# Small expert items on unsplit fp32 weights, two 64-column products side by side

### Which function is being tuned?

```python
def swiglu(x, w_gate, w_up, w_down):
    return (jax.nn.silu(x @ w_gate) * (x @ w_up)) @ w_down

def moe_swiglu(x, router_w, w_gate, w_up, w_down):
    ...
    gates = jnp.sum(jax.nn.one_hot(top_idx, N_EXPERTS) * top_w[..., None], axis=1)
    y = jnp.zeros_like(xf)
    for e in range(N_EXPERTS):
        y = y + gates[:, e:e + 1] * swiglu(xf, w_gate[e], w_up[e], w_down[e])
    return y.reshape(b, t, d)
```

### Which lines change?

Small items no longer use split weights. TensorE reads the landed fp32 block itself, with 64 token columns as stationary operand, and each k tile takes two such products, one for either half of the step's features, written to partitions 0 to 63 and 64 to 127 of the same bank. SiLU and the product with up are taken on these rows, which are transposed and copied once. The rows of the down weights are loaded in consecutive pairs, and `tile_of` picks the matching features. The large items keep their three products; their counters of split blocks count large items only, and their first six blocks' high parts no longer wait for the small item's blocks.

```diff
+        def tile_of(rows, n):
+            return rows[:, 256 * (n // 2):256 * (n // 2) + 256].rearrange("t (p j) -> t p j", j=2)[:, :, n % 2]
...
+        HALVES = (slice(0, SMALL), slice(SMALL, 2 * SMALL))
+        def small_gate(s):
+            return P[:, s % 2, 0:WIDTHS[s] // 2]
+        def small_up(s):
+            return P[:, 2 + s % 2, 0:WIDTHS[s] // 2]
+        def small_turned(s):
+            return P[:, (6, 7, 6, 5)[s], 0:WIDTHS[s] // 2]
...
-                      .rearrange("e (p j) m -> e p j m", p=128) for s in range(STEPS)]
+                      .rearrange("e (q p j) m -> e q p j m", p=128, j=2) for s in range(STEPS)]
...
-                            load(d_unit(s - 1) + q, w_down[s - 1][e, :, 2 * q:2 * q + 2, :], 2)
+                            load(d_unit(s - 1) + q, w_down[s - 1][e, q], 2)
...
+                if k < HI and after_small:
+                    act.wait_ge(unit_used, nth(i, PER_ITEM, u - HI + 1 - PER_ITEM))
+                else:
+                    act.wait_ge(unit_used, nth(i, PER_ITEM, u - HI + 1))
...
+            def small(i, whole):                                   # ScalarE
+                turn_high(after_item(i, -1), STEPS - 1)
+                xe_small(i)
+                finish(after_item(i, -1), False)
+                for s in range(STEPS):
+                    used(i, u_unit(s) - 1)
+                    act.wait_ge(h_ready, nth(i, STEPS, s))
+                    act.activation(silu[:, 0:WIDTHS[s] // 2], small_gate(s), ACT.Silu).then_inc(silu_ready, 1)
+                    if s == 0:
+                        sel_turned(i)
+                    else:
+                        small_turn_copy(i, s - 1)
...
+            def small(i, before, whole):                           # VectorE
+                turn_low(before, STEPS - 1)
+                finish_add(after_item(i, -1))
+                for s in range(STEPS):
+                    n = WIDTHS[s] // 2
+                    dve.wait_ge(unit_used, nth(i, PER_ITEM, U_MOE + u_unit(s) + n_units(s)))
+                    dve.wait_ge(silu_ready, nth(i, STEPS, s + 1))
+                    dve.wait_ge(turned, nth(i, STEPS, s))
+                    dve.tensor_tensor(hb[:, 0:n], silu[:, 0:n], small_up(s), ALU.mult).then_inc(h_ready, 1)
+                    if s == 1:
+                        next_sel(i, False)
...
             def small_in(i, unit, s, dst):                         # TensorE
                 kk_n = KD // n_units(s)
+                half = WIDTHS[s] // 2
                 for q in range(n_units(s)):
-                    w_hi, w_lo = taken(i, unit + q)
+                    w = arrived(i, unit + q)
                     for kk in range(kk_n):
                         k = kk_n * q + kk
-                        for o in range(WIDTHS[s] // 512):
-                            w = slice(WIDTHS[s] * kk + 512 * o, WIDTHS[s] * kk + 512 * o + 512)
-                            last = both_parts(P[:, bank + o, :], xe_hi[:, k], w_hi[:, w], w_lo[:, w], k == 0, k == KD - 1)
+                        for b in range(2):
+                            at = WIDTHS[s] * kk + half * b
+                            last = pe.matmul(dst[HALVES[b]], xe_f[:, k], w[:, at:at + half], start=k == 0, stop=k == KD - 1)
                     last.then_inc(unit_used, 1)
...
             def small_down(i, s):
                 pe.wait_ge(ht_ready, nth(i, STEPS, s + 1))
+                tiles = WIDTHS[s] // 128
                 for q in range(n_units(s)):
-                    w_hi, w_lo = taken(i, d_unit(s) + q)
+                    w = arrived(i, d_unit(s) + q)
                     for kk in range(2):
                         n = 2 * q + kk
-                        for o in range(2):
-                            w = slice(D * kk + 512 * o, D * kk + 512 * o + 512)
-                            last = both_parts(P[:, 4 + o, :], ht_hi[:, 128 * n:128 * n + 128], w_hi[:, w], w_lo[:, w],
-                                              s == 0 and n == 0, s == STEPS - 1 and n == WIDTHS[s] // 128 - 1)
+                        x = 128 * (n % (tiles // 2)) + SMALL * (n // (tiles // 2))
+                        for b in range(2):
+                            at = D * kk + 512 * b
+                            last = pe.matmul(P[HALVES[b], 4, :], ht_f[:, x:x + SMALL], w[:, at:at + 512],
+                                             start=s == 0 and n == 0, stop=s == STEPS - 1 and n == tiles - 1)
                     last.then_inc(unit_used, 1)
```

More of the change, by code:

```diff
@@ L180 @@
 READY = 4
-ROWS_AT, XE_AT, FINISH_AT = 1, 2, 5
+FINISH_AT = 2
 RECUR_SPLIT = 3
@@ L215, in nth, with of_large @@
     return n * i + c
+def of_large(b, n, c):
+    return b[0] * n + (n * b[1] + c)
 def after_item(i, d):
@@ L310, in trunk_kernel @@
         xe_lo = sb("xe_lo", [128, KD, CHUNK], F32R)
+        base[0] -= 2 * 4 * KD * CHUNK
+        xe_f = sb("xe_f", [128, KD, SMALL])
+        base[0] += 2 * 4 * KD * CHUNK - 4 * KD * SMALL
         turn_top = base[0]
@@ L313, in trunk_kernel @@
         ht_lo = sb("ht_lo", [128, 1024], F32R)
-        base[0] -= 4 * 1024
-        s_t = sb("s_t", [128, 8 * SMALL])
-        h_t_f = sb("h_t_f", [128, 8 * SMALL])
+        base[0] -= 2 * 4 * 1024
+        ht_f = sb("ht_f", [128, 512])
+        base[0] += 2 * 4 * 1024 - 4 * 512
         row_top = base[0]
@@ L335, in trunk_kernel @@
         cap = sb("cap", [128, NE])
-        fold = sb("fold", [128, SMALL])
         m_end = base[0]
@@ L421, in trunk_kernel @@
             sem(n) for n in ("silu_ready", "h_ready", "turned", "ht_hi_ready", "ht_ready"))
-        g_copied, u_copied, fold_ready = (sem(n) for n in ("g_copied", "u_copied", "fold_ready"))
         ys_ready, scattered, acc_added = (sem(n) for n in ("ys_ready", "scattered", "acc_added"))
@@ L483, in moe_lo @@
             return moe_raw_lo[k % MOE_RAW][:, :]
[L485 to L490, removed]
+        def tile_of(rows, n):
+            return rows[:, 256 * (n // 2):256 * (n // 2) + 256].rearrange("t (p j) -> t p j", j=2)[:, :, n % 2]
         def turn_banks(s):
             return P[:, 6:8, :].rearrange("p b n -> p (b n)") if s < STEPS - 1 else P[:, 1, :]
-        def folded(s):
-            return (P[:, 6, :], P[:, 7, :]) if s < STEPS - 1 else (P[:, 1, 0:256], P[:, 1, 256:512])
         def wide(bank, s):
@@ L825, in _, with landed, split_item_hi @@
                     after(d)
-            def split_item_hi(i, k):
+            def landed(i, k):
+                return nth(i, 16 * (PER_ITEM // MOE_RAW), 16 * (k // MOE_RAW + 1))
+            def split_item_hi(i, k, after_small=False):
                 u = U_MOE + k
-                act.wait_ge(moe_full[k % MOE_RAW], nth(i, 16 * (PER_ITEM // MOE_RAW), 16 * (k // MOE_RAW + 1)))
-                act.wait_ge(unit_used, nth(i, PER_ITEM, u - HI + 1))
+                act.wait_ge(moe_full[k % MOE_RAW], landed(i, k))
+                if k < HI and after_small:
+                    act.wait_ge(unit_used, nth(i, PER_ITEM, u - HI + 1 - PER_ITEM))
+                else:
+                    act.wait_ge(unit_used, nth(i, PER_ITEM, u - HI + 1))
                 act.activation(whi[u % HI][:, :], moe_raw[k % MOE_RAW][:, :], ACT.Copy).then_inc(hi_ready, 1)
@@ L849, in _, with gathered_rows, xe_high, xe_small @@
             split_item_hi(0, 3)
[L851 to L859, removed]
+            def gathered_rows(w):
+                return P[:, 6:8, :].rearrange("p b (k t) -> p (b k) t", t=CHUNK)[:, :, 0:w]
+            def xe_high(i):
+                act.wait_ge(gathered, nth(i, 1, 1))
+                act.activation(xe_hi[:, :, :], gathered_rows(CHUNK), ACT.Copy).then_inc(xe_hi_ready, 1)
+            def xe_small(i):
+                act.wait_ge(gathered, nth(i, 1, 1))
+                act.activation(xe_f[:, :, :], gathered_rows(SMALL), ACT.Copy).then_inc(xe_ready, 1)
+            xe_high(0)
+            def finish(i, was_small):
                 act.wait_ge(unit_used, nth(i, PER_ITEM, U_MOE + PER_ITEM))
-                act.activation(ys[:, :].rearrange("p (b n) -> p b n", b=2), P[:, 4:6, :], ACT.Copy).then_inc(ys_ready, 1)
+                if was_small:
+                    act.activation(ys[:, 0:512], P[:, 4, :], ACT.Copy).then_inc(ys_ready, 1)
+                else:
+                    act.activation(ys[:, :].rearrange("p (b n) -> p b n", b=2), P[:, 4:6, :], ACT.Copy).then_inc(ys_ready, 1)
             def used(i, k):
@@ L873, in sel_turned, with small_turn_copy, large @@
                 act.activation(sel_t[:, :], P[:, 7, 0:2 * CHUNK], ACT.Copy).then_inc(selt_ready, 1)
[L875 to L883, removed]
+            def small_turn_copy(i, s):
+                act.wait_ge(turned, nth(i, STEPS, s + 1))
+                act.activation(ht_f[:, 0:WIDTHS[s] // 2], small_turned(s), ACT.Copy).then_inc(ht_ready, 1)
+            def large(i, first, after_small, whole=False):
+                if after_small:
+                    small_turn_copy(after_item(i, -1), STEPS - 1)
+                    xe_high(i)
                 for k in range(PER_ITEM):
```

(231 more changed lines are left out.)

16 lines of the change are left out of this document (removed).

### What does the profiler show before the change?

The page is one execution under the profiler, slowest core; times in us unless marked ns, Lnnn a source line. Parts: engine busy times, 40 slices in busy tenths (PEclk is TensorE's granted clock), DMA queues, the critical chain, the costliest instruction groups (busy, mean ns, idle before and its releaser), DMA issues.

```text
span 1543.4 us, 19946 instructions
## 1 busy us (share of the span) xinstructions
PE 1427.4 (92%) x7733; PEld 1213.4 (79%) x7733; DVE 1180.2 (76%) x978; ACT 980.9 (64%) x770; POOL 27.3 (2%) x22
## 2 busy tenths in 40 slices
PE   7986899999878959999899999989999999999997
PEld 6985899999877858788677887767887777888775
DVE  5776445453768567998898888988989888888895
ACT  5545344342268336667986677895867987766893
POOL 0001000000022000000000000000000000000000
PEclk9988899999998969999999999999999999999999
DMA  9320355455344649999998999998999999999980
GB/s 300 110 82 28 110 160 169 141 178 163 105 124 147 263 175 361 333 366 346 409 396 324 374 358 337 408 413 321 364 368 340 399 408 345 350 365 332 400 351 29
DMA packets 148536, 426.38 MB, mean 276 GB/s; under 512 B 6624, under 2 KB 64608, under 8 KB 134112
## 3 DMA queue, kind: packets, MB, share of 16 engines
q1 hardware_dynamic: 148448, 425.11, 74.9%
HBM read 424.04 MB, written 1.05 MB: 275 GB/s over the span
## 4 chain that ended last, share of the span: by engine, by line
PE 66%; DVE 10%; ACT 10%; issue 6%; ACTq 0%; DVEq 0%
PE P L1520 46%; PE P L1876 5%; PE P L1877 5%; ACT whi L832 4%; PE P L1901 3%; DVE raw_lo L1252 3%; DVE over_gates_lo L1252 2%; PE P L1791 2%; PE P L1805 2%; ACT whi L620 1%; ACT hb L946 1%; DVE xbf L1210 1%; PE P L1836 1%; ACT s_t L915 0%; PE P L1543 0%
## 5 line engine op out<-in xcount | busy, mean ns | idle before, releaser
L1252 DVE TENSOR_TENSOR raw_lo<-raw,whi 128x2048 fp32r<-128x2048 f32 x168 | 375.0, 2286 | 25.7 <-ACT whi L832 25.6
L1252 DVE TENSOR_TENSOR over_gates_lo<-over_gates_raw,whi 128x2048 fp32r<-128x2048 f32 x144 | 324.5, 2286 | 21.7 <-ACT whi L832 20.8
L832 ACT ACTIVATE whi<-raw 128x2048 fp32r<-128x2048 f32 x168 | 312.0, 1909 | 28.2 <-PE P L1520 28.2
L832 ACT ACTIVATE whi<-over_gates_raw 128x2048 fp32r<-128x2048 f32 x144 | 267.2, 1910 | 12.7 <-DMA over_gates_raw<-in_moe_w_gate 7.6
L1520 PE MATMUL P<-hn_hi,whi 128*128 128x272 f32 (+1 forms) x640 | 189.2, 296 | 14.7 <-DVE hn_lo L1007 12.9
L986 DVE TENSOR_TENSOR raw_lo<-raw,whi 128x2048 fp32r<-128x2048 f32 (+3 forms) x72 | 151.9, 2132 | 60.5 <-ACT whi L620 60.5
L1876 PE MATMUL P<-whi,xe_hi 128*128 128x512 f32 x448 | 182.2, 407 | 11.9 <-DVE over_gates_lo L1252 6.7
L1520 PE MATMUL P<-hn_hi,raw_lo 128*128 128x272 f32 (+1 forms) x640 | 187.5, 293 | 0.0
L1520 PE MATMUL P<-hn_lo,whi 128*128 128x272 f32 (+1 forms) x640 | 187.4, 293 | 0.0
L1520 PE MATMUL P<-whi,xe_hi 128*128 128x512 f32 x448 | 181.0, 404 | 4.9 <-DVE xe_lo L1392 3.8
L1520 PE MATMUL P<-whi,xe_lo 128*128 128x512 f32 x448 | 177.5, 396 | 0.0
(11 more groups left out here) (286 smaller groups left out, 2486.0 us busy)
## 6 DMA issues: line engine op xcount, KB each, us to landing
raw<-in_moe_w_up SPq DMA_DIRECT2D x64, 1024.0 KB, 6.2
raw<-in_moe_w_gate SPq DMA_DIRECT2D x64, 1024.0 KB, 5.8
over_gates_raw<-in_moe_w_down SPq DMA_DIRECT2D x64, 1024.0 KB, 7.2
over_gates_raw<-in_moe_w_gate SPq DMA_DIRECT2D x48, 1024.0 KB, 7.7
raw<-in_moe_w_down SPq DMA_DIRECT2D x40, 1024.0 KB, 7.8
over_gates_raw<-in_moe_w_up SPq DMA_DIRECT2D x32, 1024.0 KB, 7.1
over_xb_raw<-in_moe_w_up SPq DMA_DIRECT2D x16, 1024.0 KB, 6.4
raw<-in_w_in_even SPq DMA_DIRECT2D x10, 1024.0 KB, 10.7
```

The costliest lines, as they stand in the source:

```text
L832: act.activation(whi[u % HI][:, :], moe_raw[k % MOE_RAW][:, :], ACT.Copy).then_inc(hi_ready, 1)
L1252: dve.tensor_tensor(moe_lo(k), moe_raw[k % MOE_RAW][:, :], whi[u % HI][:, :].bitcast(F32), ALU.subtract).then_inc(lo_ready, 1)
```

### How long did it take before?

| what | value |
|---|---|
| median of 3 runs | 1541.51 us |
| the profiled execution's own time | 1545.21 us |
| its span | 1543.4 us |
| PE (matmul) busy | 1427.4 us, 92% |
| PEld (weight load) busy | 1213.4 us, 79% |
| DVE busy | 1180.2 us, 76% |
| ACT busy | 980.9 us, 64% |
| data queue, share of 16 engines' span | 74.9%, 425.11 MB |
| mean granted TensorE clock | 0.964 of full speed |

### Did it help?

New time over old: 0.936, so faster.

The changed kernel takes 1442.88 us (median of 4 runs, 1441.32 to 1445.04) against 1541.43 us: a ratio of 0.936, 95% interval 0.935 to 0.938. The profiled execution took 1443.94 us, with a span of 1442.1 us.

The account below looks back on a forecast made before the run. The prediction took DMA to bound a pair: 215 us of loads plus some 3 us of bubble, about 219 us, 21 less. Three pairs and the last small item (about 23) save some 86 us: 1455 us, range 1425 to 1535.

Parts of the forecast that it names:

- A large item is bound by PE (127.4 us), a small one by something else.: Expert stage before the change: large items keep PE busy throughout; small ones take 112.4 us with DMA at share 1.00.
- Eight fp32 passes at 0.43 us make 72 us for 42 blocks if the halves overlap, 144 us if they queue.: Small items' unsplit products: 3.44 us of passes a block; overlap of the two 64-column halves was assumed, giving 72 us.
- worst case: Small items: halves don't overlap, each takes about 156 us, 44 more, four times; about 1715 us; slower had 0.20.
- Folds of 12 us become transposes of under 2 us.: Small items: folds of about 12 us an item are replaced by 14 transposes, under 2 us.
- A small item needs 82 us of PE, and a pair is then bound by DMA at 215 us.: Changed small item with scatter and gather about 82 us; a pair wants 209 us of PE, 215 us of DMA.
- 14 blocks that landed earlier feed the small item.: Start of a small item: 14 blocks that landed during the large item feed PE at first.
- 219 us a pair, 86 us in all, 1455 us.: Whole kernel: a pair at about 219 us, 21 less; three pairs and the last small item save some 86 us.
- 3 us of bubble: Between small and large item: the large item's splits start only after the small item, costing some 3 us a pair.
- 23 were put: Last small item: expected to save about 23 us, beside the three pairs.

### Why was the prediction right?

The main cause: a small item no longer goes at the pace of its 42 splits and the folds and copies between them, and unsplit fp32 costs TensorE no more than split weights did, because the two 64-column halves run beside each other (32 passes take 7.02 us, and 13.88 us when both halves go to the same columns). So a small item takes 87 us instead of 112 and eats into the blocks that landed during the large item; DMA, no longer stopped by full buffers in the large items, runs at 410 instead of 349 GB/s there, and a pair of items takes what its 84 loads take, 216 us instead of 240.

- *A large item is bound by PE (127.4 us), a small one by something else.* Held. With the kernel before relieved of half the products of its small items (those with the low weight parts) the time fell by 19 us of some 156, and VectorE was busy 39.67 of 40 us in one stretch of a small item (34.45 in the stretch before). The prediction named the splits and the high DMA rate together, and the two are close: 42 splits take VectorE 96 us and 42 loads at 410 GB/s 107 us, where the item took 112.4. Two things speak against the loads: from the first small item on no wait of the kernel before names one, and a block landed 6 to 8 us after its issue, against 14 to 19 in the changed kernel, where loads do queue. How much PE still counted there is not settled, as its granted clock fell to 0.76 in that run. Nor is the share of the folds and copies: the change removed them together with the splits, and no run removed one alone.
- *Eight fp32 passes at 0.43 us make 72 us for 42 blocks if the halves overlap, 144 us if they queue.* Held at both ends. 32 passes took 7.02 us, and 13.88 us when both halves were sent to the same 64 columns; the kernel then took 1708.27 us. The prediction's worst case, 1715 us, was that kernel. The overlap was assumed, not derived from the trace: no row of the kernel before had two such products. On this one step the prediction was a bet, and it was lucky.
- *Folds of 12 us become transposes of under 2 us.* Nearly: a step's four took 0.68 us, so an item's 14 about 2.4 us.
- *A small item needs 82 us of PE, and a pair is then bound by DMA at 215 us.* Held. PE was busy for 83.7 us of the small item, and pairs took 215 to 217 us. With half of the k tiles of the small items left out the kernel took 1434.45 us, only 8 us less, though some 144 us of products were gone.
- *14 blocks that landed earlier feed the small item.* Held, and it carries more than the prediction gave it: with 7 buffers the kernel took 1506.63 us, 64 us of the 99 were lost. At 403 GB/s some 33 blocks come in during a small item's 86.6 us, so about 9 of the 42 that it uses have to be there already.
- *The order of the down rows* was left out of the sum, rightly: with the old addresses the kernel took 1445.26 us, the same within the intervals.
- *219 us a pair, 86 us in all, 1455 us.* This sum was 12 us short. Between the two profiled spans 101 us are gone (98.6 between the medians, as the profiled execution of the kernel before lay 3.7 us above its median). Three pairs give 71.5 instead of 63, as they came out at 215 to 217 us: the prediction put 3 us of bubble on top of the 215 us of the loads, but while TensorE stood still for 2.36 us before a large item DMA went on, at 412 GB/s in the 40 us around it. From the last small item's start to the end are 94.9 instead of 121.4 us, 26.5 where 23 were put. And 3.3 us come from the first large item, for which nothing was put. Of these, 1.7 us are its product with up, which is now written in plain order: in the chain of waits, where VectorE paces this item, it takes 1.22 instead of 2.06 to 2.08 us, twice. Another 1.5 us are its first 48 matmuls, 11.37 instead of 12.85 us; they vary from execution to execution and are no gain, as they took 12.88 us when the changed kernel read the down blocks at their old addresses.

### What carries over to other kernels?

When two kinds of work alternate and one is slower and the other faster than the loads, the pair is bound by the loads only if the buffers let the fast kind draw on what landed during the slow one: here a pair took 216 us with 14 buffers and 232 with 7. Look at DMA's rate in the slow kind; where it is below that of the fast kind, as 349 against 410 GB/s here, loads stop for full buffers, and a faster fast kind can still gain. Splitting weights for a cheaper matmul format pays only while the splitting engine keeps up, and its time for a block is to be held against what the pair leaves, not against the block's load alone: 42 splits took VectorE 96 us, less than the 107 us of 42 loads, but beside a large item of 127 us a small one had only 88 us if a pair was to take 215. Where an operand has at most 64 columns, two products on either half of the array can pay for a format of twice the passes.

### What did the runs show of the hardware?

Two fp32 products with 64 stationary columns each, one writing partitions 0 to 63 and the other 64 to 127, overlapped almost fully, though each shows as two passes and the kernel issues the products in turn: 0.22 us a pass against 0.43 when both wrote partitions 0 to 63. Weight loads did not show: those of 64 columns took 0.14 us each, under the running products. One queue of 1 MB loads, on one core, held 410 GB/s for whole items of 130 us. The Trainium skill ("DMA: Bandwidth & Descriptors", Where 436 GB/s comes from) puts the ceiling of the fabric at 435 GB/s. The measured 410 are 6% below it.
